# Streaming encoder step on eight cores: eight opening FFN tiles multiplied without the shift, the shift added later as a bias

### What is the reference?

```python
mod = jax.nn.silu(c) @ w_ada + b_ada                               # (B, 9D)
sh1, sc1, gt1, sh2, sc2, gt2, sh3, sc3, gt3 = jnp.split(mod, N_MOD, axis=-1)
h = modulate(rmsnorm(x, g_ffn1), sh1, sc1)       # norm(x) * (1 + sc1) + sh1
x = x + 0.5 * gt1[:, None, :] * swiglu(h, w_ffn1_in, w_ffn1_out)
# swiglu: a, b = split(h @ w_in); (silu(a) * b) @ w_out;  D_MODEL 1024, D_FF 2816
```

### Which lines change?

The load order, the plan of the opening and the first tiles change:

- The four w_ada scale parts are loaded first, with w1i 0 and 1 between them; then x block 1, and the four shift parts after x block 1 has landed. b_ada and the gains g go ahead of x block 0 on a semaphore of their own; x block 2 starts after the last shift part.
- Eight tiles, j 0 to 3 of tb 0 and tb 1, are multiplied with norm(x) * (1 + scale) alone ("bare", one VectorE operation for each feature block). Their a and b sums are copied out of PSUM to SBUF as f32: those of tb 0 into the region of x block 3, those of tb 1 into that of h of block 2.
- Once the shift is there, 64 matmuls of three columns make w1i^T * shift for j 0 to 3 (bias), and silu(a + bias) * (b + bias) is formed from the copies (bare_gate). The full modulation of tb 0 and 1 is made as well, for their tiles j 4 to 6.
- x block 3 now waits until the gates of the four tb 0 copies are done, since they lie in its region. Its squares remain at tiles j 0 and 1 of tb 2, and its stat behind tile (1, 2). The squares and the stat of tb 2 move to the tiles of tb 0.
- The forget-gate sums (csum) of the cache move to tb 2 and later. SyncE's loads of their input stay behind x blocks 3 and 4 in its program.

```diff
@@ -321,78 +321,139 @@
 
     add("in_c")
     for q in range(4):
-        add("ada_in", q=q)
-        if q == 1:
-            ring.pump(2)
+        add("ada_in", kind=1, q=q)
+        if q in (0, 1):
+            ring.pump(q + 1)
+    add("in_ada_const")
     add("in_x", tb=0)
     add("in_const")
-    ring.pump(3)
     add("in_x", tb=1)
     add("consts")
+    ring.pump(4)
+    for q in range(4):
+        add("ada_in", kind=0, q=q)
     ring.pump()
     for tb in (2, 3, 4):
         add("in_x", tb=tb)
     add("csb")
 
+    def ada_slice(kind, q, bank):
+        add("ada_slice", kind=kind, q=q, bank=bank, free=list(emptied[bank]))
+        emptied[bank] = [("dve", ("ada_slice", kind, q))]
+
+    def first_mm(q):
+        for k in (2 * q, 2 * q + 1):
+            add("first", i=k)
+
+    def bare_mods(tb, lo, hi):
+        for i in range(lo, hi):
+            add("bare", tb=tb, i=i, bank=nbank[tb])
+
+    def bare_tile(j, tb, steps=False):
+        n = cnt["ffn"]
+        cnt["ffn"] += 1
+        ba, bb = n % 2, 2 + n % 2
+        gates[("w1i", j, tb)] = n
+        bare_of[n] = (j, tb)
+        if n > 1:
+            add("bare_mm", n=n, j=j, tb=tb, ba=ba, bb=bb, steps=steps, free_a=list(emptied[ba]),
+                free_b=list(emptied[bb]))
+        emptied[ba] = [("act", ("bare_a", n))]
+        emptied[bb] = [("dve", ("bare_b", n))]
+        return lambda: add("bare_out", n=n, ba=ba, bb=bb, pe=("first", 7) if n < 2 else ("ffb", n))
+
+    def bare_gates(lo, hi):
+        for n in range(lo, hi):
+            add("bare_gate", n=n, j=bare_of[n][0], tb=bare_of[n][1])
+
+    bare_of = {}
     cnt["stat"] = 3
     for i in range(8):
         n_sq(0, 0, i)
     n_stats(0, 0)
     cnt["stat"] = 1
-
-    def ada_slice(q):
-        bank = (4, 5, 6, 4)[q]
-        add("ada_slice", q=q, bank=bank, free=list(emptied[bank]))
-        emptied[bank] = [("dve", ("ada_slice", q))]
-
-    def first_mm(q):
-        for k in (2 * q, 2 * q + 1):
-            add("first", i=k)
-
-    ada_slice(0)
-    n_mod(0, 0, 0)
-    n_mod(0, 0, 1)
+    ada_slice(1, 0, 4)
+    bare_mods(0, 0, 2)
     for q in range(1, 4):
-        ada_slice(q)
+        ada_slice(1, q, (4, 5, 6, 4)[q])
         first_mm(q - 1)
-        n_mod(0, 0, 2 * q)
-        n_mod(0, 0, 2 * q + 1)
+        bare_mods(0, 2 * q, 2 * q + 2)
     first_mm(3)
-    add("first_out")
-    for j in range(2):
-        gates[("w1i", j, 0)] = j
-        emptied[j] = [("act", ("silu", j))]
-        emptied[2 + j] = [("dve", ("gate", j))]
-    cnt["ffn"] = 2
+    out0, out1 = bare_tile(0, 0), bare_tile(1, 0)
+    out0()
+    out1()
     add("ones")
+    bare_tile(2, 0)()
+    for i in range(8):
+        n_sq(0, 1, i, "dve" if i % 2 == 1 else "act")
+    n_stats(0, 1, on_vec=True)
+    bare_mods(1, 0, 8)
+    bare_tile(3, 0)()
+    bare_tile(0, 1, steps=True)()
+    bare_tile(1, 1)()
+    ada_slice(0, 0, 4)
+    ada_slice(0, 1, 6)
+    for i in range(4):
+        n_mod(0, 0, i)
+    bare_tile(2, 1)()
+    ada_slice(0, 2, 4)
+    ada_slice(0, 3, 6)
+    for i in range(4, 8):
+        n_mod(0, 0, i)
+    add("shift")
+    bare_tile(3, 1)()
+    add("bias", bank=4, free=list(emptied[4]))
+    emptied[4] = [("dve", "bias")]
     many = lambda what, lo, hi: [(what, k) for k in range(lo, hi)]
-    pre = [[[], [], many("sq", 0, 8), [], many("mod", 0, 2), many("mod", 2, 5), many("mod", 5, 8), []],
-           [many("sq", 0, 4), many("sq", 4, 8), [], many("mod", 0, 3), many("mod", 3, 6), many("mod", 6, 8), [], []]]
+    pre = [many("sq", 0, 4), many("sq", 4, 8), [], many("mod", 0, 3), many("mod", 3, 6), many("mod", 6, 8), [], []]
 
     def ahead(tb, j):
-        for what, i in pre[tb > 0][j]:
+        for what, i in pre[j]:
             if what == "sq":
-                n_sq(0, tb + 1, i, "dve" if tb == 0 and i % 2 == 1 else "act")
+                n_sq(0, tb + 1, i)
             else:
                 n_mod(0, tb + 1, i)
 
     add("lfc_in", s=0, hf=0)
     add("lfc_in", s=0, hf=1)
+    for i in range(6):
+        n_mod(0, 1, i)
+    ffn_in("w1i", 4, 0)
+    for i in range(6, 8):
+        n_mod(0, 1, i)
+    bare_gates(4, 6)
+    ffn_in("w1i", 5, 0)
+    for i in range(8):
+        n_sq(0, 2, i, "dve" if i % 2 == 1 else "act")
+    bare_gates(6, 8)
+    ffn_in("w1i", 6, 0)
+    n_stats(0, 2, on_vec=True)
+    for i in range(4):
+        n_mod(0, 2, i)
+    ffn_in("w1i", 4, 1)
+    for i in range(4, 8):
+        n_mod(0, 2, i)
+    ffn_in("w1i", 5, 1)
+    bare_gates(0, 2)
+    ffn_in("w1i", 6, 1)
+    bare_gates(2, 4)
     sums = [(0, 0), (0, 1), (1, 0), (1, 1)]
-    for tb in range(5):
+    done_sums = 0
+    for tb in range(2, 5):
         for j in range(JB1):
             if tb < 4:
                 ahead(tb, j)
-            if tb > 0 or j > 1:
-                ffn_in("w1i", j, tb)
-            if tb < 4 and j == (2, 1)[tb > 0]:
-                n_stats(0, tb + 1, on_vec=tb == 0)
+            ffn_in("w1i", j, tb)
+            if tb < 4 and j == 1:
+                n_stats(0, tb + 1)
             if tb < 4 and j == JB1 - 1:
                 ahead(tb, JB1)
-            if tb > 0 and j == 0:
-                add("csum", s=sums[tb - 1][0], hf=sums[tb - 1][1])
-                if tb < 3:
-                    add("lfc_in", s=1, hf=tb - 1)
+            if j == 0 or (tb, j) == (2, 3):
+                s, hf = sums[done_sums]
+                done_sums += 1
+                add("csum", s=s, hf=hf)
+                if s == 0:
+                    add("lfc_in", s=1, hf=hf)
 
...
+        SHB = SCR[:, 4096:4120]
+        BIAS = CVO[:, 0:24]
+
+        def bare_buf(n, a):
+            if n < 4:
+                o = XOFF[3] + (2 * n + a) * 512
+                return RX[:, o:o + 512]
+            return H[:, 2 * (n - 4) + a, 1024:2048].bitcast(F32)
+
...
+                    pe.wait_ge(ada_in[kind][q], 0)
                     bank_free(t)
-                    for i_, kind in enumerate((1, 0)):
-                        v = ada_early(kind, q).rearrange("p (j k n) -> p j k n", j=2, k=8)
-                        for j2 in range(2):
-                            o = i_ * 6 + j2 * 3
+                    v = ada_early(kind, q).rearrange("p (j k n) -> p j k n", j=2, k=8)
+                    for j2 in range(2):
+                        for i in range(8):
+                            ins = mm(PB[b][:, j2 * 3:j2 * 3 + 3], lhsT=v[:, j2, i, :], rhs=CSB[:, i * 3:i * 3 + 3],
+                                     start=i == 0, stop=i == 7)
+                    ins.then_inc(*pe_done.mark(("ada_slice", kind, q)))
+                elif k == "bias":
+                    b = t["bank"]
+                    pe.wait_ge(dve_done, "shift")
+                    bank_free(t)
+                    for j in range(4):
+                        v = wtile(("w1i", j))
+                        for a in range(2):
+                            o = (j * 2 + a) * 3
                             for i in range(8):
-                                ins = mm(PB[b][:, o:o + 3], lhsT=v[:, j2, i, :], rhs=CSB[:, i * 3:i * 3 + 3],
+                                ins = mm(PB[b][:, o:o + 3], lhsT=v[:, a, i, :], rhs=SHB[:, i * 3:i * 3 + 3],
                                          start=i == 0, stop=i == 7)
-                    ins.then_inc(*pe_done.mark(("ada_slice", q)))
+                    ins.then_inc(*pe_done.mark("bias"))
+                elif k == "bare_mm":
+                    j, tb, n_ = t["j"], t["tb"], t["n"]
+                    t0, n = TBS[tb]
+                    weights_ready(("w1i", j))
+                    for free in (t["free_a"], t["free_b"]):
+                        for who, key in free:
+                            pe.wait_ge(done[who], key)
+                    v = wtile(("w1i", j))
+                    if not t["steps"]:
+                        pe.wait_ge(dve_done, ("bare", tb, 7))
+                    order = [(a, i) for i in range(8) for a in range(2)] if t["steps"] else [
+                        (a, i) for a in range(2) for i in range(8)]
+                    for a, i in order:
+                        if t["steps"]:
+                            pe.wait_ge(dve_done, ("bare", tb, i))
+                        ins = mm(PB[t["bb"] if a else t["ba"]][:, 0:n], lhsT=v[:, a, i, :], rhs=H[:, i, t0:t0 + n],
+                                 start=i == 0, stop=i == 7)
+                    ins.then_inc(*pe_done.mark(("ffb", n_)))
...
-                    pe.wait_ge(act_done, ("mod", 0, 0, i))
+                    pe.wait_ge(dve_done, ("bare", 0, i))
...
                     act.wait_ge(dve_done, ("mod", p, tb, i))
+                    if p == 0 and tb < 2:
+                        act.wait_ge(pe_done, ("ffb", 4 * tb + 3))
+                    if p == 0 and tb in (2, 3):
+                        act.wait_ge(dve_done, ("gate", 7))
                     for (lo, ln_, seq_) in segs(tb):
...
-                elif k == "first_out":
-                    act.wait_ge(pe_done, ("first", 7))
-                    for j in range(2):
```

(127 more changed lines are left out.)

### What did one profiled run look like?

How to read it: one execution, slowest core, us unless ns; L and a number is a source line. 1 busy time by engine, 2 the same in 40 slices (tenths; PEclk the granted TensorE clock), 3 DMA queues, 4 the chain that set the end, 5 groups by cost and what they waited for, 6 DMA issues and landing times.

```text
span 1823.3 us, 36326 instructions; the slowest of 8 cores (1819.9 to 1823.3 us)
## 1 busy us (share of the span) xinstructions
PE 1758.5 (96%) x13200; PEld 945.3 (52%) x13200; DVE 723.2 (40%) x1398; ACT 763.8 (42%) x1492; POOL 330.7 (18%) x557
## 2 busy tenths in 40 slices
PE   2899999999998999999999999999999999999997
PEld 1345545554454565656565665655444444544444
DVE  1343233122256445454545445454742223222255
ACT  2563100111266666666666666665751110111134
POOL 2012000111244121111111112112610000000044
PEclk9999999999999999999999999999999999999999
DMA  9703602897136332313233322333223210422113
GB/s 175 200 17 49 111 12 30 133 169 115 41 133 140 83 86 38 86 36 86 43 88 58 81 65 58 77 114 69 96 47 58 36 29 1 81 35 36 18 60 137
DMA packets 43069, 138.01 MB, mean 76 GB/s; under 512 B 5888, under 2 KB 8464, under 8 KB 40048
## 3 DMA queue, kind: packets, MB, share of 16 engines
q0 software_dynamic: 25168, 80.78, 27.2%
q1 hardware_dynamic: 17728, 54.90, 8.5%
HBM read 180.18 MB, written 36.22 MB: 119 GB/s over the span
## 4 chain that ended last, share of the span: by engine, by line
PE 93%; DMA 3%; DVE 1%; ACT 1%; issue 1%; POOL 0%; DVEq 0%; ACTq 0%; POOLq 0%; SPq 0%
PE pb L1197 34%; PE pb L1230 22%; PE pb L1219 21%; PE pb L1285 6%; PE pb L1299 4%; PE pb L1243 3%; DMA RG<-w_ada 2%; PE pb L1281 1%; PE pb L1173 1%; DMA RX<-xT 1%; PE pb L1354 0%; PE pb L1321 0%; PE pb L1339 0%; DMA wsall<-w1i 0%; DVE tw L1558 0%
## 5 line engine op out<-in xcount | busy, mean ns | idle before, releaser
L1197 PE MATMUL pb<-H,wsall 128*128 128x512 bf16 (+1 forms) x3488 | 645.4, 347 | 8.4 <-DMA wsall<-w1i 2.8
L1230 PE MATMUL pb<-H,wsall 128*128 128x512 bf16 (+1 forms) x2240 | 489.6, 346 | 0.0
L1197 PEld LDWEIGHTS pb<-H,wsall 128*128 128x128 bf16 x3488 | 311.9, 98 | 339.8 <-issue 14.3
L1492 ACT ACTIVATE RG<-pb 128x512 bf16<-128x512 f32 (+3 forms) x688 | 347.8, 530 | 176.3 <-PE pb L1285 127.0
L1219 PE MATMUL pb<-RG,wsall 128*128 128x512 bf16 (+1 forms) x2080 | 386.0, 347 | 1.7 <-DVE RX L1611 1.0
L1425 ACT ACTIVATE tw<-pb 128x512 bf16<-128x512 f32 (+1 forms) x218 | 115.3, 530 | 600.3 <-PE pb L1197 593.1
L1581 DVE TENSOR_TENSOR RG<-pb,tw 128x512 bf16<-128x512 f32 (+1 forms) x218 | 132.6, 611 | 474.8 <-PE pb L1197 422.0
L1219 PEld LDWEIGHTS pb<-RG,wsall 128*128 128x128 bf16 x2080 | 186.2, 98 | 198.3 <-issue 2.7
L1230 PEld LDWEIGHTS pb<-H,wsall 128*128 128x128 bf16 x2240 | 197.8, 97 | 149.0 <-issue 0.2
L1299 PEld LDWEIGHTS pb<-RX,RG 128*128 128x128 bf16 x2176 | 139.8, 98 | 102.0 <-issue 2.4
L1285 PE MATMUL pb<-RX 68*128 68x512 bf16 (+1 forms) x570 | 188.3, 345 | 0.0
(11 more groups left out here) (144 smaller groups left out, 934.3 us busy)
## 6 DMA issues: line engine op xcount, KB each, us to landing
wsall<-w_in POOLq DMA_DIRECT2D x32, 512.0 KB, 7.2
wsall<-w_ada POOLq DMA_DIRECT2D x28, 512.0 KB, 12.3
wsall<-w1i POOLq DMA_DIRECT2D x22, 512.0 KB, 13.6
wsall<-w2i POOLq DMA_DIRECT2D x22, 512.0 KB, 9.3
RX<-xT SPq DMA_DIRECT2D x4, 2048.0 KB, 10.9
xs<-RX SPq DMA_DIRECT2D x4, 2048.0 KB, 7.1
kT<-RX SPq DMA_DIRECT2D x32, 256.0 KB, 3.7
vo<-RX SPq DMA_DIRECT2D x32, 256.0 KB, 2.5
```

The lines of the kernel that those rows point to most:

```text
L1197: ins = mm(PB[b][:, 0:n], lhsT=v[:, a, i, :], rhs=H[:, i, t0:t0 + n], start=i == 0, stop=i == 7)
L1230: ins = mm(PB[b][:, 0:n], lhsT=v[:, t["half"], i, :], rhs=H[:, i, t0:t0 + n], start=i == 0, stop=i == 7)
L1492: actv(out=PT[t["pt"]][:, lo:hi], in_=PB[t["bank"]][:, lo:hi], func=AF.Exp).then_inc(*act_done.mark(("exp", t["n"])))
```

### How fast was the old version?

| what | value |
|---|---|
| time, median of 3 | 1831.78 us (1830.67 to 1832.57) |
| profiled execution: its time | 1824.83 us |
| profiled execution: span of the slowest core | 1823.3 us (cores 1819.9 to 1823.3) |
| PE busy | 1758.5 us, 96% of the span |
| DVE / ACT / POOL busy | 723.2 / 763.8 / 330.7 us |
| chain that ended last | PE 93%, DMA 3%, DVE 1%, ACT 1%, issue 1% |
| granted TensorE clock, all cores | 0.987 to 0.995 of full speed |

### Did it help?

New time over old: 1.008, so slower.

| | kernel before | changed kernel |
|---|---|---|
| undisturbed executions | 1830.67 to 1833.91 us (median 1832.17) | 1846.28 and 1846.60 us |
| ratio to before, 95% interval | | 1.008 [1.0064, 1.0096] |
| span of the slowest core | 1823.3 us | 1845.1 us |
| PE busy in that span | 1758.5 us | 1754.8 us |
| stat of block 3 starts (TensorE) | 115.3 us | 127.1 us |

A forecast was written before the change was run, and what follows sets the result against it. TensorE, 93% of the chain, was the bound: block 3's stat 12 us earlier, less 8 us idle for x block 3, gives 4 us, about 3.8 after a slow clock; hence 1828 us, range 1820 to 1834.

The forecast's parts named there:

- its chain (gates, load, squares, stat): After tile (6, 1): three gates of 0.61 us, x block 3's load about 8, eight squares of 0.58, a silu; 15 us.
- 8 us of idle time: Before the stat of block 3: TensorE has 6.9 us of tiles during 15 us, so it idles 8.
- The front: Opening loads and first tiles: scale parts land near 33.4 us, x block 1 near 43.5, remaining bare tiles run from 49.
- some waits: Unsized term in TensorE's sum from 49 us to the end of tile (6, 1), beside tiles, shift, bias and stat.
- the end of tile (6, 1), 96.5 us: Bare tiles from 49 us, shift and bias matmuls, stat, six tiles and some waits end near 96.5 us.
- the way to the other side: Copies, double modulation and late shift delay VectorE and ScalarE: tile (6, 1) ends at 104, kernel 1835.5 us; no separate chance.
- 19.15 us for 5.5 tiles: TensorE's chain before the change, about 5.5 tiles, used to price one tile of 16 matmuls at 3.45 us.
- the 39.6 us: Opening: time claimed for ten casting loads ahead of x block 1, of which the change removes four.

### Why was the prediction wrong?

**The main cause.** The changed kernel is 0.8% slower, 14.3 us, because x block 3 is loaded too late. Copies of the first four tiles of block 0 lie in its region until VectorE's products (gates) of these copies are made, which stand around tile (6, 1), that is j 6 of block 1. The load was issued at 112.5 us and landed at 122.1, ScalarE's squares ended at 126.9, and TensorE, whose tiles had run out at 115.65 us, waited 11.4 us for them before it could sum them (the stat of block 3). With the copies put in other places, where other loads wait for them that are not needed soon, the wait was 0.5 us and the ratio to the kernel before fell from 1.008 to 1.0015. With the copies left there and their four gates moved up behind tiles (4, 0) and (5, 0), the ratio was 1.0014. The kernel before, with that load held for the gate of tile (6, 1), took 8.8 us more.

**What was right.** The prediction named this wait, its chain (gates, load, squares, stat) and its place. It gave 15 us from the end of tile (6, 1) to the stat, and 8 us of idle time. The front came later than its sum. Its terms put the start of tile (4, 0) at 70.3 us, or near 74 if all of its "some waits" (3.9 us of the whole sum, placed nowhere) belong there; it was 75.8. The bare tiles went on at 53.9 us and not at 49: x block 1 landed at 46.7 us, not 43.5, and the stat of block 1 took 3.1 us at a granted clock of 0.83.

**The step that failed: the end of tile (6, 1), 96.5 us.** It was 107.1. The prediction took the six tiles from (4, 0) to (6, 1) and the stat between them at TensorE's own durations, 22.4 us; what ScalarE and VectorE have to do there it priced at nothing, but for a share of those 3.9 us. They took 31.3 us. Of the 8.9 us more, 6.7 are waits: 0.89 and 1.23 for a silu, and 4.62 for block 2's squares. Most of the rest is low clock (granted 0.92 from 87.5 to 108 us): the stat took 2.8 us (91.8 to 94.6) and not 1.7, and the two tiles behind it 7.69 us instead of 7.07. The reason is the second, full modulation of blocks 0 and 1, which the change adds. Its operations alternate between VectorE and ScalarE through two buffers, one pair in about 0.84 us (1.67 us for two, below), and in ScalarE's program six of block 1's stand ahead of the silu of tile (4, 0), all eight ahead of block 2's squares:

```profile
75.95 1.41 DVE L1699 SCALAR_TENSOR_TENSOR tw<-RX,DER,pb 128x512 f32<-128x512 f32 x2
76.80 1.38 ACT L1506 ACTIVATE H<-tw,MOD 128x512 bf16<-128x512 f32 x2 [1.75 <-DVE tw L1699]
77.62 1.41 DVE L1699 SCALAR_TENSOR_TENSOR tw<-RX,DER,pb 128x512 f32<-128x512 f32 x2 [0.26 <-ACT H L1506]
78.46 1.38 ACT L1506 ACTIVATE H<-tw,MOD 128x512 bf16<-128x512 f32 x2 [0.29 <-DVE tw L1699]
79.29 1.41 DVE L1699 SCALAR_TENSOR_TENSOR tw<-RX,DER,pb 128x512 f32<-128x512 f32 x2 [0.26 <-ACT H L1506]
80.13 1.38 ACT L1506 ACTIVATE H<-tw,MOD 128x512 bf16<-128x512 f32 x2 [0.29 <-DVE tw L1699]
81.53 1.28 ACT L1537 ACT_TABLE_LOAD   x1
82.82 0.60 ACT L1537 ACTIVATE tw<-pb 128x512 bf16<-128x512 f32 x1
```

With that modulation left out (and the copies in other places) the same six tiles and stat took 24.6 us, the stat of block 3 started 7.6 us earlier than with it, and the kernel took 8.6 us less, 5.8 less than the kernel before. So the new load order does give a lead, and this is where it went. The prediction had this only as the way to the other side, with tile (6, 1) at 104 us and 1835.5 us in all.

**The wait's length was short by 4.9 us.** The prediction gave 15 us from the end of tile (6, 1) to the stat; it was 20. The last gate ended 5.4 us behind the tile, not 1.8 (three gates of 0.61 us). ScalarE, held by block 2's modulation, came to the silu of tile (5, 1), which had ended at 102.3 us, only at 107.9, and from there the silus and gates of tile (5, 1), two copies, tile (6, 1) and the last two copies follow each other until 112.5. The load took 9.53 us, not 8; x block 1 had taken 9.51 in the kernel before. The late tile (10.6 us) and the longer wait put the stat of block 3 at 127.1 us where 111.5 was forecast.

**Small slips in the sum.** 19.15 us for 5.5 tiles are 3.48 us for one, not 3.45. A load of 9.5 us behind scale parts at 33.4 us lands at 42.9, not 43.5. And the 39.6 us are those of one load, issued at 6.5 us, until it landed at 46.0; the first of the ten was issued at 1.6 us. None of this changes the outcome: the scale parts had landed by 33.9 us.

**What was left over.** When block 4's stat starts, the changed kernel is 14.5 us behind. The wait is 11.4 of them; the lead is gone, and 0.3 us more, by its start; the other 2.7 come between the stats of blocks 3 and 4, which lie 25.9 us apart before and 28.6 after. With the load in time they lie 27.2 apart, so 1.4 of the 2.7 go with the idle time: the stat took 3.31 us instead of 1.89, behind 11 us with a granted clock of 0.67. The other 1.3 come with a wait of 1.17 us for a silu that all variants with the new order have. The trace points at the forget-gate sums, which the change moved here: their scan on VectorE stands ahead of two modulations, and ScalarE waits 2.98 us for these, where beside other tiles it waits 1.54. In the kernel before this scan ran at 112.8 us. No run puts it back, so this part is not shown.

```profile
140.07 1.26 DVE L1727 TENSOR_TENSOR_SCAN RG<-tw,RG 16x512 f32<-16x512 f32 x1
142.33 1.38 ACT L1506 ACTIVATE H<-tw,MOD 128x512 bf16<-128x512 f32 x2 [2.98 <-DVE tw L1699]
145.34 10.52 PE L1296 MATMUL pb<-H,wsall 128*128 128x512 bf16 x47 [1.17 <-ACT tw L1537]
```

**The constants put first.** x block 0 landed at 20.8 us instead of 13.8, behind b_ada and the gains. With it first again the stat of block 3 came 3.0 us earlier, but the time (ratio 1.0008, against 1.0015 with the constants first) does not resolve it.

**The clock.** Behind 11 idle us the eight matmuls of the stat took 3.31 us, 0.41 each, which is the 1.2 GHz level; in continuous work, at a granted clock of 1.00, they took 1.89. The Trainium skill, "TensorE: Matmul & The Clock Gate", section "What's actually happening", says that the array's clock is at 1.2 GHz after idleness and at 2.4 GHz when busy. This trace agrees.

### What carries over to other kernels?

A buffer lent out to copies delays the next load into its region until the last reader; ask for each lent buffer when its owner's load must start, and put the readers before that, here four gates moved by a few places, worth some 12 us (ratio 1.0079 to the kernel before without the move, 1.0014 with it). When TensorE is freed from loads, sum the other engines' in-order programs for the same stretch as well: work added to engines that idle for more than half of the span (ScalarE is busy for 41% of it, and for 14.25 of the 20.5 us from 87.5 to 108) still delays whatever stands behind it. And an early lead counts only if nothing later waits for a fixed chain of its own.

### What did the hardware show?

- The x block 0 load, issued 0.9 us later and behind two small loads (108 and 48 KB) on the same queue, landed 7.0 us later (20.8 against 13.8 us), while the casting loads of the GpSimd queue ran beside it. With x block 0 first again and all other loads in the new order, ScalarE had it at 13.1 us instead of 20.9, so it is the place on SyncE's queue, not the new order of the casting loads, that delays it. What of it is the later issue and what the two small loads ahead, these runs do not separate.
- A table load of ScalarE takes 1.28 us, here in the path of the first silu after the logarithm and exponential of a norm (at 81.53 us in the lines on the modulation). The Trainium skill, "ScalarE: Activation LUTs", section "What ACT_TABLE_LOAD costs", states about 1283 ns for the load itself; the trace agrees.
